# The down matrices of the expert teams issued from ScalarE's DMA queue instead of SyncE's

### What does this kernel compute?

```python
D_MODEL, D_EXPERT, N_EXPERTS = 1024, 512, 32
def hier_moe(h, w_rg, b_rg, w_re, b_re, w_gate, w_up, w_down):
    ...
    weights = p_grp * top_p / jnp.sum(top_p, axis=-1, keepdims=True)
    expert = grp * EXPERTS_PER_GROUP + top_i
    ...
    def run_block(args):
        e, tok, w = args
        xb = xt[tok]
        hid = jax.nn.silu(xb @ w_gate[e]) * (xb @ w_up[e])
        return (hid @ w_down[e]) * w[:, None].astype(xb.dtype)
```

### What does the change do?

For teams 1 to 6 the four loads of the down matrices are issued by ScalarE, on its own queue (q10), after the wait for the gate phase, the wait for the turned choosers and the team's sigmoid. SyncE leaves its third phase out for these teams, and so goes on to wait for the end of up, for the next gate loads. The last team's down pieces stay with SyncE. ScalarE's loop over the teams is now unrolled in the way of SyncE's and TensorE's (two teams ahead of it, and two per turn), since the buffers depend on the parity.

```diff
@@ SyncE, team(g, it, look, odd)
                     for phase in range(3):
                         if phase == 2:
+                            if look:
+                                return
                             sp.wait_ge(m_gate, g + 1)
                         elif not second:
                             sp.wait_ge(m_y_full if phase else m_up, g * 2 if phase else g)
@@ ScalarE
-            def team(g, it, look):
+            def team(g, it, look, odd):
                 act.wait_ge(m_gate, g + 1)
                 act.wait_ge(m_swt, g + 1)
                 act.activation(mE, ps[:, 2, :], ACT.Sigmoid, scale=slot_root).then_inc(m_sig, 1)
+                if look and not (isinstance(g, int) and g == 0):
+                    side = side_of(odd, 2)
+                    for e in range(TEAM):
+                        src = a["w_exp_down_2"][0].rearrange("e f n -> (e f) n")[
+                            bass.ds(it * (TEAM * D_EXPERT) + e * D_EXPERT, D_EXPERT), :].rearrange("(p k) n -> p k n", p=P)
+                        act.dma_start(pairs[side][e].rearrange("p (k c) -> p k c", k=4), src).then_inc(pair_loaded[side][e], 16)
                 if not look:
                     act.activation(sm[:, 126:127], one[:, 0:1], ACT.Sqrt)
                 act.wait_ge(m_h_turned, g + 1)
@@
             act.wait_ge(moe_gain_loaded, 16)
-            over_teams(act, first, team)
+            over_teams(act, first, team, peel=2)
```

### Where does the old version spend its time?

One profiled execution on the slowest core, in us unless ns is written; L12 is line 12 of the kernel. 1 busy time (PEld: TensorE's weight loads), 2 busy tenths in 40 slices (PEclk: granted clock), 3 DMA queues, 4 the chain that ended last, 5 costly groups with the idle time before them and its releaser, 6 DMA issues.

```text
span 1296.0 us, 18674 instructions
## 1 busy us (share of the span) xinstructions
PE 1137.9 (88%) x7742; PEld 876.2 (68%) x7742; DVE 691.4 (53%) x980; ACT 464.3 (36%) x618; POOL 47.9 (4%) x101
## 2 busy tenths in 40 slices
PE   9999999999999999999999999998746665756656
PEld 8978888889998888888999999963313122222211
DVE  7966777778788787777577677642011010101012
ACT  6574433345666433335455545331001010101001
POOL 6410000000000000000000000000000000000000
PEclk9999999999999999999999999999879788778778
DMA  8434455555435365556653566899999999999995
GB/s 257 155 111 139 163 195 195 194 194 172 158 127 163 127 218 180 179 180 228 194 163 113 188 240 238 317 424 430 431 431 430 431 430 431 431 432 429 431 428 223
DMA packets 129373, 343.48 MB, mean 265 GB/s; under 512 B 10642, under 2 KB 99876, under 8 KB 115476
## 3 DMA queue, kind: packets, MB, share of 16 engines
q1 hardware_dynamic: 127516, 337.83, 68.0%
q0 software_dynamic: 1536, 4.33, 1.1%
q10 hardware_dynamic: 248, 0.28, 0.1%
HBM read 341.36 MB, written 2.62 MB: 265 GB/s over the span
## 4 chain that ended last, share of the span: by engine, by line
PE 70%; DMA 21%; DVE 3%; ACT 3%; issue 1%; SPq 1%; ACTq 0%; DVEq 0%
PE ps L1547 12%; PE ps L1449 10%; PE ps L1451 10%; PE ps L1450 10%; DMA arena<-in_w_exp_up_dram 8%; DMA arena<-in_w_exp_down_dram 6%; DMA arena<-in_w_exp_gate_dram 6%; PE ps L2033 6%; PE ps L1549 6%; PE ps L2063 3%; PE ps L1346 1%; PE ps L1361 1%; SPq L632 1%; PE ps L1316 1%; PE ps L1474 1%
## 5 line engine op out<-in xcount | busy, mean ns | idle before, releaser
L2246 DVE TENSOR_TENSOR piece_lo<-ring,piece_hi 128x2048 fp32r<-128x2048 f32 x118 | 266.8, 2285 | 26.1 <-ACT piece_hi L878 25.6
L878 ACT ACTIVATE piece_hi<-ring 128x2048 fp32r<-128x2048 f32 x118 | 223.5, 1914 | 141.7 <-PE ps L1451 80.4
L2033 PE MATMUL ps<-ring,arena 128*32 128x512 f32 x768 | 143.4, 719 | 102.8 <-DMA arena<-in_w_exp_up_dram 34.9
L1547 PE MATMUL ps<-HT_both,piece_hi 128*128 128x512 f32 x640 | 226.9, 399 | 0.0
L1549 PE MATMUL ps<-HT_both,piece_lo 128*128 128x256 f32 x640 | 179.7, 281 | 0.0
L2033 PEld LDWEIGHTS ps<-ring,arena 128*32 128x32 f32 x768 | 37.9, 129 | 199.6 <-issue 199.0
L1547 PEld LDWEIGHTS ps<-HT_both,piece_hi 128*128 128x128 f32 x640 | 120.3, 188 | 29.6
L1549 PEld LDWEIGHTS ps<-HT_both,piece_lo 128*128 128x128 f32 x640 | 120.9, 189 | 0.7
L1449 PE MATMUL ps<-HT_both,piece_hi 128*128 128x256 f32 x368 | 104.8, 285 | 0.0
L1450 PE MATMUL ps<-HT_both,piece_hi 128*128 128x256 f32 x368 | 104.1, 283 | 0.0
L1451 PE MATMUL ps<-HT_both,piece_lo 128*128 128x256 f32 x368 | 104.1, 283 | 0.0
(11 more groups left out here) (499 smaller groups left out, 2094.6 us busy)
## 6 DMA issues: line engine op xcount, KB each, us to landing
ring<-in_w_exp_gate_dram SPq DMA_DIRECT2D x22, 2048.0 KB, 18.5
ring<-in_w_exp_up_dram SPq DMA_DIRECT2D x20, 2048.0 KB, 19.5
ring<-in_w_exp_down_dram SPq DMA_DIRECT2D x18, 2048.0 KB, 18.8
ring<-in_ffn_w_gate_dram SPq DMA_DIRECT2D x22, 1024.0 KB, 5.1
ring<-in_ffn_w_up_dram SPq DMA_DIRECT2D x22, 1024.0 KB, 5.1
ring<-in_ffn_w_down_dram SPq DMA_DIRECT2D x22, 1024.0 KB, 6.9
ring<-in_w_in_dram SPq DMA_DIRECT2D x20, 1024.0 KB, 5.1
arena<-in_w_exp_up_dram SPq DMA_DIRECT2D x8, 2048.0 KB, 24.3
```

Of the source, the lines that this page charges most:

```text
L878: act.activation(piece_hi[:, h % HI_SLABS, :], ring[:, k % RING, :], ACT.Copy).then_inc(hi_made, 1)
L1547: pe.matmul(b, hi[:, kt, c], HT_both[:, :, kt * T:(kt + 1) * T], start=kt == 0, stop=False, skip_group_check=True)
L2033: ins = pe.matmul(ps[own, 2 + up, :], mGT[:, kt, own], w[e][:, k4 if team0 else kt, :], start=(kt == 0), stop=(kt == KT - 1))
L2246: ve.tensor_tensor(piece_lo[k % RING][:, :], ring[:, k % RING, :], piece_hi[:, h % HI_SLABS, :].bitcast(F32), ALU.subtract).then_inc(split, 1)
```

### How fast was the old version?

| | |
|---|---|
| time, median of 3 | 1294.74 us (1294.43 to 1296.65) |
| profiled execution | 1297.98 us, span 1296.0 us |
| PE / DVE / ACT busy | 88% / 53% / 36% of the span |
| PE busy in the last 12 slices of 40 | 4 to 8 tenths |
| DMA in the same slices | 424 to 432 GB/s, but for the last one, 223 GB/s |
| DMA on q1 (SyncE) / q10 (ScalarE) | 337.83 MB / 0.28 MB |
| share of the chain that ended last | PE 70%, DMA 21% |

### What did the forecast say?

The prediction took DMA transfers at 431 GB/s to bound the expert teams. It added 3.5 us of idle or half-filled DMA to 1294.7 us, with the tail unchanged, giving 1298.2 us, range 1293.5 to 1312.

### Did it help?

New time over old: 1.0042, so close to no change.

The change made the kernel slower: 1301.22 us, median of 5 (1300.79 to 1301.89), against 1294.77 us (1294.43 to 1296.9) beside it. The ratio of the two is 1.0042, 95% interval 1.0031 to 1.0053, or 5.4 us on 1294.77. The bare medians are 6.5 us apart.

A forecast was written before the change was run, and what follows sets the result against it.

The forecast's parts named there:

- The transfers bound the stage, and a second queue buys no bandwidth: Expert teams: DMA engines fully busy at 431 GB/s, TensorE working 22 of 40 us, so the change cannot buy bandwidth.
- With equal sharing up lands some 8 us later, and the gate issue moves from 10 us ahead of the end of down to just that end: Each team: up lands near 1093 instead of 1085.3, down still ends near 1104.6, new gate loads move at about 1104.
- Down starts to move one sigmoid (0.69 us) and some 1.3 us after gate's end: Down's loads start at about 1076.7, beside what is left of up, about 7.8 us of transfer.
- Up's matmuls take 9.05 us, perhaps 10 after the longer wait: Up's matmuls on TensorE end at 1102.5 to 1103.5; only then can SyncE issue the next gate loads.
- 0 to 1.5 us in each of six teams, likeliest 3.5 us in all: Idle or half-filled DMA once in each of six teams, 0 to 9 us in all, likeliest 3.5.
- If ScalarE's queue had priority, 1350 us: Full priority for down on the DMA engines: some 10 us idle a team, 1350 us; no separate chance given.
- if two queues kept the engines fuller, 1292 us: Two queues fill the engines 0.8% better over 340 us of teams 1 to 6: 1292 us; faster overall had 0.07.

### Why was the prediction right, and where it was off?

The main cause of the 0.42% is lost transfer time, not the cost of a second queue or ScalarE's work. ScalarE's queue started down beside the rest of up. The two shared the DMA engines (52.3% and 48.7% in one stretch), so the up matrices, which TensorE needs first, landed later, while down landed early and lay idle. TensorE ended up's matmuls later, the next gate loads could be issued only when almost nothing was left to move, and the DMA ran partly dry: 339 and 329 GB/s in two windows of 10 us that had 436 and 426 before. With 0.6 us in a third window that makes 5.0 us of shortfall, and the mean rate over the whole stretch of teams, 425 instead of 431 GB/s over 360 us, gives 5.0 us as well. The time lost is 5.4 us by the ratio (1.0042, interval 1.0031 to 1.0053), and the last up phase began 5.93 us later.

- The transfers bound the stage, and a second queue buys no bandwidth: right. In most 10 us windows of the stage the rate was 424 to 437 GB/s, as before. The Trainium skill, "DMA: Bandwidth & Descriptors", section "Issuing engines are not separate DMA queues", says that DMAs of the scalar and sync engines run on the same 16 DMA engines and interleave; the trace agrees, with 432 GB/s for both queues together from 1020 to 1034 us.
- With equal sharing up lands some 8 us later, and the gate issue moves from 10 us ahead of the end of down to just that end: right in the two teams that dip. In the second of them up's matmuls started 19.1 us after down's issue, where one team of the kernel before had 10.65, and the gate loads were issued just as down's ended. In the two teams after it the gate loads still came early enough for a rate of 428 and 433 GB/s over the 10 us windows at their issue. The Trainium skill, "DMA: Bandwidth & Descriptors", section "Queues, rings and completion order", has each DMA engine go round its rows packet by packet; 2.85 MB on ScalarE's queue beside 2.82 MB on SyncE's in one team agree with it, but 4.23 beside 3.11 MB in another do not come out as equal shares.
- Down starts to move one sigmoid (0.69 us) and some 1.3 us after gate's end: too early. The issue went out 0.14 us after the sigmoid had started, so the sigmoid cost next to nothing, but down's first bytes came 3 us behind the issue (1017.41 us, first bytes between 1020 and 1021). Less of up was then left to share with, 6.8 us of transfer (2.93 MB) instead of 7.8.
- Up's matmuls take 9.05 us, perhaps 10 after the longer wait: the lengthening did not come. In the six teams they took 9.4 us on average after waits of 10 to 21 us, and 9.3 us before the change, after waits of 7 to 11 us.
- 0 to 1.5 us in each of six teams, likeliest 3.5 us in all: the step that was off in size and in place. The loss lay mostly in two teams, 2.1 and 2.3 us, with 0.6 us in a third and none that can be seen in the others: 5.0 us, inside the range given but above its likeliest value. The prediction took one team as all teams. That the total came so near is in part luck: two teams lost more than the 1.5 us allowed, and three lost nothing. Up had almost the same amount left in four teams, 2.8 to 3.1 MB. In the two that dip ScalarE's queue carried 58% and 55% of the bytes until up was through, and 30.2 and 29.4 us passed from down's issue to the next gate issue; in the next two it carried 50% and 48%, and 26.6 and 26.5 us passed. In the first team up was almost through when down started (about 0.7 MB), and in the last one of the loop 1.95 MB were left. Why the shares differ is not settled; no run set them.
- If ScalarE's queue had priority, 1350 us; if two queues kept the engines fuller, 1292 us: neither was seen. Some 10 us in each of six teams would have been 1355 us. ScalarE's queue did get more than half in some teams, and there up landed later, as this rival says of a share above half.

The cause is shown by runs that changed one thing each. With down issued 3.6 us after gate's end on the same second queue (the sigmoid ahead of it cut in 32 pieces) 0.9 MB of up instead of 2.9 was left when down started, both dips went, and the ratio to the kernel before fell from 1.0042 to 1.0016 (1.0006 to 1.0025). Holding up's end back by 3.65 us a team cost nothing with one queue (1.0005, 0.9996 to 1.0015), but took the kernel with two queues to 1.0113 (1.0097 to 1.0128). Unrolling ScalarE's loop alone gave 1.0000 (0.9991 to 1.0009). What stays open is most of the 0.16% left with the later issue: its profiled execution was its fastest and shows about 1 us.

### What carries over to other kernels?

Where transfers bound a stage and consumers need them in a fixed order, one queue in that order serves the next one needed at the full rate. A second queue makes it share with one needed later, and the loss appears where the late arrival holds back the next issue. Before moving loads to another queue, work out for each phase how far ahead of the queue's running dry the issue comes, and what of that slack the sharing takes: here it took all of some 10 us in two teams and most of it in others. The first cost was only 5 us, but the kernel had lost most of its margin: a further delay of 3.65 us a team, free before, then cost 9.2 us in all. If two queues must be used, issue the load needed later when the one needed first is nearly through; here that took the ratio from 1.0042 to 1.0016, still not below the one queue.

### What did the runs show of the hardware?

The granted clock shows in the length of a group of matmuls. In the changed kernel the 64 matmuls of a gate phase took 7.07 us after 2.63 us of idle TensorE and 8.69 us after 6.53 us; those of two up phases took 9.42 and 10.03 us after 20.76 and 19.33 us. In the idle-heavy window from 1000 to 1040 us the granted clock was 0.69 of full speed, in that from 1040 to 1080, where TensorE was busy for 31 us, 0.88. In the up phase of 10.03 us single matmuls of the same shape took 1.07 us at the start of the group and 0.60 us behind it. The length of the wait did not order the groups beyond that: in the kernel before, one took 10.02 us after 5.79 us of idle time and another 8.73 us after 9.48 us. So a wait ahead of a group can lengthen the group too, but a wait of 20 us cost no more in this way than one of 6 to 10.

ScalarE's loads go out while its own arithmetic is still running: the issue came 0.14 us after the start of a sigmoid of 0.69 us, and with the sigmoid in 32 pieces it came 9 pieces ahead of the last. Down's first bytes then moved 3 us behind the issue, and the first bytes of the gate loads issued at 1046.76 us moved between 1047 and 1048 us, when little else was in flight.
